# A two-layer pool and short-convolution encoder on eight cores: blocks of at most 512 tokens, tanh gates, norm roots by power, and a moved output projection

### What is the reference?

```python
def encoder_layer(x, ...):
    h = rmsnorm(x, g_pre_mix)
    u = h @ w_in                       # columns: pool | B | C | V | gate_a | gate_b, 1024 each
    y_a = multiscale_pool_branch(u_pool, pool_w, pool_scale)     # windows 2, 4, 8, 16
    y_b = b_gate * depthwise_conv3(c_gate * v)
    m = sigmoid(ga) * y_a + sigmoid(gb) * y_b
    x = x + rmsnorm(m @ w_out, g_post_mix)
    f = rmsnorm(x, g_pre_ffn)
    hid = silu(f @ w_ffn_gate) * (f @ w_ffn_up)                  # 2816 wide
    x = x + rmsnorm(hid @ w_ffn_down, g_post_ffn)
    return x

def rmsnorm(x, g):
    return x * rsqrt(mean(x * x) + EPS) * g
```

### What does the change do?

- The segment with overlap is cut into 4 blocks of 416 and one of 400 in place of 4 of 516, so there are 25 blocks in all; the first layer has 13.
- A sigmoid is 0.5 tanh(x/2) + 0.5, two ScalarE passes; silu is one pass, and VectorE multiplies once for it where it did twice.
- A norm's sum of squares is 4 to 6 matmuls (by the width) in which the data are the weights and the moving side is one column of ones. The result lies folded over the partitions, 4 or 6 values on each. VectorE divides and adds EPS, GpSimd raises to the power -0.5, and two DMAs on the sync engine's queue bring the root to DRAM and back onto all 128 partitions.
- The output projection of block p+1 comes after 5 of the 22 steps of gate and up of block p; the first group of the mixer of block p+2 comes at their end; hf is made in a chain of its own, that starts with the down projection.
- The two projection buffers om_t and of_t are one, o_t. The partial sums for the pre-feed-forward norm go from VectorE to GpSimd.
- The diff also holds a way with seven products for eight (names with seven, gp, dp, job, hid_sum, hf_sum). Its constants are SEVEN_G = SEVEN_D = 99, and the blocks are 25, so none of it is run.

```diff
-BLK = 516
+BLK = 512
...
-                ws, a = [516] * 4, -PAD
+                ws, a = [416] * 4 + [400], -PAD
...
+def fold(w):
+
+    q = 4 if w <= 512 else 6
+    return w // q, q
...
-    def norm(self, name, p, w):
-        self.group("nm", name, p, n=halves(w), main=False)
-        self.counted("rstd", name, p)
+    def rstd_steps(self, name, p, w):
+
+        def root():
+            if name != "nd":
+                self.group("nm", name, p, main=False)
+            self.counted("rvar", name, p)
+            self.counted("rpow", name, p)
+
+        def away():
+            self.slot[name, p] = len(self.slot)
+            self.counted("rput", name, p, by="rput_" + ("pp" if name == "nd" else name))
+
+        def back():
+            self.rst_before[name, p] = self.rst_user.get(SHARE[name])
+            self.rst_user[SHARE[name]] = (name, p)
+            self.counted("rget", name, p, by="rget_" + ("pp" if name == "nd" else name))
+
+        return [root, None, away, None, back, None]
...
+        return (self.rstd_steps("wo", p, w) + [(lambda k=k: step(k)) for k in range(KC + 2)]
+                + [store, None] + self.rstd_steps("x2", p, w))
...
-        self.defer(40 if p else 8, self.chain_mix(p), ("m", p))
+        self.defer(16 if p else 8, self.chain_mix(p), ("m", p), first=True)
...
+        if p + 1 < NPH:
+            self.drain(("m", p + 1))
+            self.defer(0, self.chain_hf(p + 1), ("h", p + 1), first=True)
...
+    def beside(self, p):
+
+        if p + 1 < NPH:
+            self.w_out(p + 1)
...
+            if j == 4:
+                self.beside(p)
+        if p + 2 < NPH:
+            un = self.first_front(p + 2)
+            self.front_a(p + 2, 0, un)
+            self.front_b(p + 2, 0)
...
+        self.drain(("m", 0))
+        self.defer(0, self.chain_hf(0), ("h", 0))
...
+        self.drain(("h", 0))
...
         self.gate_up(0)
-        self.w_out(1)
         self.down(0)
...
             self.gate_up(p - 1)
-            self.w_out(p)
...
+                        for i in range(q):
+                            mm = e.matmul(ps[0:m, b * 512 + i:b * 512 + i + 1], lhsT=sumt[SHARE[name]][:, i:w:q],
+                                          rhs=ones[:, :], start=True, stop=True)
...
+                    if i == 1:
+                        act.wait_ge(sig_step, num[s] - 1)
+                        e.activation(out=tmp, in_=tmp, func=AF.Copy, bias=0.5, scale=0.5).then_inc(sig_step, 1)
...
+                    if what == "g":
+                        e.activation(out=tmp, in_=bank(what, p, c, w=ow), func=AF.Silu).then_inc(sig_step, 1)
+                    else:
+                        e.activation(out=tmp, in_=bank(what, p, c, w=ow), func=AF.Tanh, scale=0.5).then_inc(sig_step, 1)
...
-                    e.activation(out=sv(dst, halves(w)), in_=src, func=AF.Ln, bias=epst[:, 0:1],
-                                 scale=1.0 / D).then_inc(rstd_step, 1)
-                    act.wait_ge(rstd_step, q - 1)
-                    e.activation(out=dst, in_=dst, func=AF.Exp, scale=-0.5).then_inc(rstd_step, 1)
...
+                elif kind == "rpow":
...
+                    e.tensor_tensor(out=rp[at][0:m, 0:q], in0=rv[at][0:m, 0:q], in1=nhalf[0:m, 0:q],
+                                    op=ALU.pow).then_inc(powed, 1)
...
+                elif kind == "rput":
...
+                    sp.wait_ge(powed, num["rpow", name, p])
+                    e.dma_start(out=roots[v, 0:m * q].rearrange("(m q) -> m q", q=q),
+                                in_=rp[at][0:m, 0:q]).then_inc(root_out[at], 16)
+                elif kind == "rget":
...
+                    sp.wait_ge(root_out[at], 16 * num["rput", name, p])
...
+                    e.dma_start(out=rst[SHARE[name]][:, 0:w],
+                                in_=roots[v:v + 1, 0:w].to_broadcast([128, w])).then_inc(root_in[at], 16)
```

More of the change, by code:

```diff
@@ L59, with third, jobs_of @@
 NPH = len(PH)
+N0 = sum(q[0] == 0 for q in PH)
 def halves(w):
     return 1 if w <= 512 else 2
+def fold(w):
+    q = 4 if w <= 512 else 6
+    return w // q, q
+def third(kind, i):
+    return i % 11 % 3 if kind == "gu" else i // 2 % 3
+def jobs_of(p):
+    if 3 <= p <= 5:
+        gs = [("gs", 0, n) for n in range(NG) if n % 3 == p - 3]
+        ds = [("ds", 0, i) for i in range(NP) if i % 3 == p - 3]
+    elif 6 <= p <= 9:
+        gs, ds = [("gs", 1, p - 6)], [("ds", 1, p - 6)]
+    elif 10 <= p <= 13:
+        gs, ds = [("gs", 1, n) for n in (2 * p - 16, 2 * p - 15) if n < NG], []
+    else:
+        return []
+    if SEVEN_G > NPH:
+        gs = []
+    if SEVEN_D > NPH:
+        ds = []
+    rounds = []
+    while gs or ds:
+        first = ds.pop(0) if ds else gs.pop(0)
+        rounds.append([first] + ([gs.pop(0)] if gs else []))
+    return rounds
 class Order:
@@ L97, in __init__ @@
         self.sq_user = [None] * NSQ
-        self.waiting = []
-        self.todo = [(k, i) for k in ("vc", "gb", "od", "gu", "dd") for i in range(FULL[k])]
+        self.acc_before = {}
+        self.acc_user = {}
+        self.rst_before = {}
+        self.rst_user = {}
+        self.slot = {}
+        self.jobs = []
+        self.job_before = {}
+        self.waiting = []
+        self.credit = 0
+        self.tail = None
+        self.todo = [(k, i) for i in range(KC) for k in ("vc", "gb", "od")]
+        if SEVEN_G > NPH:
+            self.todo += [("gu", i) for i in range(JC)]
+        if SEVEN_D > NPH:
+            self.todo += [("dd", i) for i in range(KC)]
         self.converting = False
@@ L175, in issue, with take @@
         return True
-    def take(self, kind, *key, n=1):
+    def take(self, kind, *key, n=1, hold=False):
         b = self.bank_next
-        if b + n > 8:
-            b = 0
+        while b + n > 8 or any(b + h in self.open for h in range(n)):
+            b = (b + 1) % 8
         self.bank_next = (b + n) % 8
@@ L212, in run_step, with spend, tick @@
         if not it[1]:
-            self.waiting.pop(0)
+            self.waiting.remove(it)
+        return f is not None
     def drain(self, tag):
[L216 to L223, removed]
+        for it in [it for it in self.waiting if it[2] == tag]:
+            while it[1]:
+                self.run_step(it)
+    def spend(self, nmm):
+        self.credit = min(self.credit + nmm, 32)
         for it in self.waiting:
             it[0] -= nmm
+    def tick(self):
+        while self.credit >= 8:
+            self.credit -= 8
+            for it in list(self.waiting):
+                if it[0] <= 0 and self.run_step(it):
+                    break
     def take_sg(self, *user):
@@ L258, in prep_direct @@
         self.num["nd", p] = self.num["nd", p, KC - 1]
-        self.counted("rstd", "nd", p)
+        for f in self.rstd_steps("nd", p, PH[p][5] + 2 * PAD):
+            if f is not None:
+                f()
         for k in range(KC):
@@ L330, in gates, with run_tail @@
         self.counted("mix", p, c)
-        if c % 2 == 0:
+        if c % 2 == 0 or (SEVEN_G > NPH and c % 4 > 0) or (SEVEN_D > NPH and c % 4 == 3):
             self.convert("mix", p, c)
+    def run_tail(self):
+        if self.tail is not None:
+            f, self.tail = self.tail, None
+            f()
     def mixer(self, p):
         l = PH[p][0]
+        rounds = jobs_of(p)
+        loaded = []
         for c in range(KC + 1):
-            if c < KC:
-                self.front(p, c, self.load("vc", l, c, ("vc", p, c)))
+            if c >= 2 and c % 2 == 0 and rounds:
+                loaded = [self.job_load(job, s, p) for s, job in enumerate(rounds.pop(0))]
+            if 0 < c < KC:
+                un = self.load("vc", l, c, ("vc", p, c))
+                self.front_a(p, c, un)
+                if c == 1:
+                    self.run_tail()
+                if c % 2 == 1:
+                    for q in loaded:
+                        self.job_sum(q)
+                self.front_b(p, c)
+                if c % 2 == 1:
+                    for q in loaded:
+                        self.job_store(q)
+                    loaded = []
             if c > 0:
@@ L380, in step @@
                 self.put("y_add", p, k // 2)
-        return [first, None, None] + [(lambda k=k: step(k)) for k in range(KC)]
+        return self.rstd_steps("dn", p, PH[p][5]) + [(lambda k=k: step(k)) for k in range(KC)]
     def w_out(self, p):
@@ new lines, in gate_up_seven @@
+    def gate_up_seven(self, p):
+        l = PH[p][0]
+        x, y, z = {}, {}, {}
+        beyond = p + 2 < NPH
+        for n in range(NG + 1):
+            if n < NG:
+                x[n] = self.load("gx", l, n, ("gx", p, n))
+                self.take("gq", p, n, hold=True)
+                self.product("gp", 1, p, n, 4)
+            if n > 0:
+                self.take_sg("t3", p, n - 1)
+                self.counted("copy", "g", 3, p, n - 1, by="copy")
+                self.counted("add", "g", 22, p, n - 1, by="add")
+            if n < NG:
+                self.take("gr", p, n)
```

(146 more changed lines are left out.)

768 lines of the change are left out of this document (517 added, 251 removed).

### Where does the old version spend its time?

One profiled execution on the slowest core, in us unless ns is written; L12 is line 12 of the kernel. 1 busy time (PEld: TensorE's weight loads), 2 busy tenths in 40 slices (PEclk: granted clock), 3 DMA queues, 4 the chain that ended last, 5 costly groups with the idle time before them and its releaser, 6 DMA issues.

```text
span 5299.7 us, 93885 instructions; the slowest of 8 cores (5284.0 to 5299.7 us)
## 1 busy us (share of the span) xinstructions
PE 5179.0 (98%) x31463; PEld 3069.9 (58%) x31463; DVE 2974.7 (56%) x3934; ACT 2881.6 (54%) x4685; POOL 1366.3 (26%) x1164
## 2 busy tenths in 40 slices
PE   7999999999999999999999999999999999999998
PEld 4545545555455678888776555455454554555543
DVE  5546547466375564645546466475564654755633
ACT  4556455564554645545455555565555655656544
POOL 1332323213222132221322213222132132221221
PEclk9999999999999999999999999999999999999999
DMA  8899989897586775766646566466475664765644
GB/s 177 187 182 195 232 194 226 230 215 203 168 215 184 193 205 170 205 185 181 194 147 193 170 179 197 150 201 190 156 204 166 178 200 151 202 185 166 181 141 127
DMA packets 308325, 984.23 MB, mean 186 GB/s; under 512 B 30000, under 2 KB 42672, under 8 KB 305200
## 3 DMA queue, kind: packets, MB, share of 16 engines
q1 hardware_dynamic: 222272, 734.59, 44.1%
q0 software_dynamic: 47168, 146.69, 17.4%
q10 hardware_dynamic: 38416, 96.96, 6.3%
HBM read 943.72 MB, written 162.66 MB: 209 GB/s over the span
## 4 chain that ended last, share of the span: by engine, by line
PE 86%; DVE 6%; issue 4%; ACT 2%; DMA 2%; POOL 1%; DVEq 0%; SPq 0%; ACTq 0%; POOLq 0%
PE ps L831 33%; PE ps L788 30%; PE ps L847 16%; PE ps L815 6%; DVE hf_t L1258 1%; DVE tm L1131 1%; DVE of_t L1266 1%; DMA ring<-hgb 1%; DVE tm L1113 1%; POOL ac L1303 1%; DMA ring<-hod 0%; PE ps L870 0%; ACT sg L953 0%; ACT tm L937 0%; POOL x_t L1311 0%
## 5 line engine op out<-in xcount | busy, mean ns | idle before, releaser
L788 PE MATMUL ps<-hm_t,ring 128*128 128x258 bf16 (+4 forms) x13888 | 1946.3, 302 | 18.8 <-DVE sg L1157 9.4
L831 PE MATMUL ps<-hf_t,ring 128*128 128x512 bf16 (+1 forms) x9856 | 1840.1, 349 | 8.2 <-DVE hf_t L1258 6.6
L788 PEld LDWEIGHTS ps<-hm_t,ring 128*128 128x128 bf16 x13888 | 1350.5, 97 | 605.2 <-issue 28.1
L831 PEld LDWEIGHTS ps<-hf_t,ring 128*128 128x128 bf16 x9856 | 961.8, 98 | 875.5 <-issue 11.0
L847 PE MATMUL ps<-hid,ring 128*128 128x512 bf16 (+1 forms) x4928 | 931.0, 351 | 0.0
L1303 POOL TENSOR_TENSOR ac<-ac,sq 128x512 f32<-128x512 f32 (+3 forms) x420 | 511.9, 1219 | 1579.5 <-ACT sq L906 1566.9
L950 ACT ACTIVATE sg<-ps 128x512 f32<-128x512 f32 (+1 forms) x912 | 538.7, 591 | 619.3 <-PE ps L831 548.5
L1176 DVE TENSOR_TENSOR sg<-ps,sg 128x512 f32<-128x512 f32 (+1 forms) x528 | 365.5, 692 | 889.8 <-ACT sg L955 889.3
L847 PEld LDWEIGHTS ps<-hid,ring 128*128 128x128 bf16 x4928 | 484.6, 98 | 437.7
L953 ACT ACTIVATE sg<-sg,onef 128x512 f32<-128x512 f32 (+1 forms) x912 | 658.8, 722 | 86.3 <-ACT sg L950 2.7
L955 ACT ACTIVATE sg<-sg 128x512 f32<-128x512 f32 (+1 forms) x912 | 575.1, 631 | 85.4 <-ACT sg L953 2.6
(11 more groups left out here) (72 smaller groups left out, 2916.5 us busy)
## 6 DMA issues: line engine op xcount, KB each, us to landing
ring<-hgu SPq DMA_DIRECT2D x425, 512.0 KB, 4.0
ring<-hgb SPq DMA_DIRECT2D x154, 768.0 KB, 8.3
ring<-hdd SPq DMA_DIRECT2D x146, 704.0 KB, 4.6
ring<-hvc SPq DMA_DIRECT2D x169, 512.0 KB, 5.8
ring<-hod SPq DMA_DIRECT2D x178, 256.0 KB, 3.6
ring<-wcs SPq DMA_DIRECT2D x170, 256.0 KB, 5.9
ring<-wgu POOLq DMA_DIRECT2D x59, 512.0 KB, 12.7
yout<-x_t ACTq DMA_DIRECT2D x11, 2048.0 KB, 13.0
```

Of the source, the lines that this page charges most:

```text
L788: mm = e.matmul(pv(b, 1, w), lhsT=lhs, rhs=src[:, k, lo + h * w:lo + h * w + w], start=(k == 0), stop=(k == KC - 1))
L831: mm = e.matmul(pv(order.bank[kind, p, j] + h, 1, w), lhsT=wt(u, off + k * 128), rhs=hf_t[:, k, h * w:h * w + w], start=(k == 0), stop=(k ...
```

### How long did it take before?

| | |
|---|---|
| measured time, median of 3 | 5308.82 us (5303.74 to 5403.16) |
| profiled execution: its own time | 5301.29 us |
| its span (slowest core; others from 5284.0) | 5299.7 us |
| TensorE busy | 5179.0 us, 98% |
| VectorE busy | 2974.7 us, 56% |
| ScalarE busy | 2881.6 us, 54% |
| GpSimd busy | 1366.3 us, 26% |
| mean granted TensorE clock, each core | 0.992 to 0.993 |

### What was predicted before the run?

The prediction took TensorE to bound the kernel. From 5309 us it took 33 for matmuls, 40 for waits and 10 for the clock, and added 20 for exposed trips: about 5245 us, 8 times in 10 between 5190 and 5300.

### What happened to the run time?

The kernel now needs 9.2% more time.

The changed kernel is slower: 1.0916 times the kernel before, 95% interval 1.0887 to 1.0945. Its profiled execution took 5813.38 us with a span of 5811.7 us, where before had 5299.7.

A forecast was written before the change was run, and what follows sets the result against it.

The forecast's parts named there:

- TensorE bounds the kernel, and work off the other engines gains nothing: Whole kernel: TensorE busy 5179.0 of 5299.7 us, so shorter ScalarE and VectorE work gains almost nothing by itself.
- In steady state matmuls cover the two DMA trips: Norm roots' trips to DRAM and back: hidden behind matmuls in steady state, exposed only at the start and end.
- 20 us more for the exposed trips: First two norms, before the first gate and up, and the end: uncovered root trips add 20 us in all.
- About 40 us of waits taken away, and 10 from the clock: TensorE: later sums and earlier output projection remove about 40 us of waits; the clock gives back 10 us.
- 33 us from fewer and wider matmuls: Blocks replacing those of 516 tokens: same tokens, 40% fewer matmuls in that stage, an estimated 33 us less.
- The norms' matmuls come out even: Norm sums: a matmul of about 0.38 us becomes 4 to 6 weight loads with one column each, taken as even.
- The way to slower that the prediction named: Sync queue: root waits hold weight loads, about 1.5 us for each of 100 norms, near 5400 us; over 2% slower: 0.04.

### Why was the prediction wrong?

The main cause is the trip of every norm's root through DRAM. Added alone to the kernel before, it cost 351 us (5362 to 5713 us on one chip; 317 to 320 by other executions of the kernel before on that die); taken out of the changed kernel, with the root itself and its power left out and all places in the order kept, it gave 274 us back (5748 to 5474 us), or 343 if each is set against the kernel before on its own chip (455 - 112). The whole loss is 455 us. TensorE's 57 to 91 us of waits for late weights are a part of it that is mostly not the trip's: 40 to 81 us of them are there without it.

Point by point:

- **"TensorE bounds the kernel, and work off the other engines gains nothing" is not contradicted, and was not tried alone.** ScalarE went from 2881.6 to 1807.6 us busy, and every kernel that had this took longer than before, without the trip too (112 us).
- **"In steady state matmuls cover the two DMA trips" is the step that failed.** The prediction looked at whether there was other work for TensorE, which there was, and not at where in its fixed order the next sum stood. A round trip took 14 us where it was followed (4.5 us out, 9.2 back). From the power's end to the landing of the copy back, the 100 roots of the slowest core took 7.1 to 40.0 us, with a median of 20.8 in the first 1200 us and 11.7 after. Between the matmuls that close the two sums of a block lie 144 matmuls, in the case followed those of the narrowest block, of 400 tokens; the chain between them (root, trip, scaling, adding, squaring, summing) took 39 us where these took 25, and TensorE stood for 13.8. Waits for these sums were 191.7 us on the slowest core. With the second sum put 64 matmuls later, and nothing else changed, they fell from 182.7 to 26.0 us on one core of each kernel, and the time by 166 us, to 5582 us (by 235 if each is set against before on its own chip, 455 - 220).
- **The chain also holds up what stands behind it.** VectorE waited 407.6 us in all for the roots before the projections, and 153.2 us for those after the output projection; the hid products (silu of gate, times up), which free TensorE's banks, waited behind these steps. Without the trip TensorE's 33.8 us of waits for these products were gone. The Trainium skill (TensorE: Matmul & The Clock Gate, "Architectural detail: the array is 16× 32×32, not 1× 128×128") calls ScalarE's and VectorE's queues strictly first in, first out; the trace agrees: VectorE did nothing for 20.69 us ahead of one step that needed a root, made such a product 0.7 us after it, and TensorE had stood 9.74 us for that product.
- **"20 us more for the exposed trips" was mis-sized.** The first alone cost 41 us (first projection at 62.89 us, before at 21.95): for 26.5 us its store stood on the sync engine's queue behind stores of weights that had yet to land, and from its issue to VectorE's use of the root it was 12.6 us more. The trip put into the kernel before shows the same wait, 43.3 us. At the end the trip takes 7 us (5789.98 to 5797.08).
- **"About 40 us of waits taken away, and 10 from the clock" came out the other way.** TensorE is without a matmul for 474 us on a core near the median (5750.3 - 5276.5), before for 111 (5286.9 - 5176.0): 363 us more. The other 100 us between these two cores are in longer busy time (5276.5 - 5176.0). The mean granted clock fell from 0.993 to 0.966; by my estimate that is 5747.9 x 0.034 - 5292.9 x 0.007 = 158 us over these spans, a part of it while TensorE was idle anyway. It followed the waits: 0.63 during the wait of 13.8 us and 0.84 in the 16 us after, with TensorE busy all through those.
- **"33 us from fewer and wider matmuls" was too much.** The kernel before with blocks of 416 alone took 0 to 13 us less (5285 and 5298 us, against 5298). It waited 2 to 41 us for weights, where before had 0 to 10, and 9 to 12 us for sums instead of 33.
- **"The norms' matmuls come out even" was about right.** The one-column matmuls of after are 0.17 to 0.26 us each and 54 us in all, where the wide ones of before were 46.
- **The way to slower that the prediction named, a sync queue held by each root so that the weights come late, at 1.5 us a norm, had the right part of the change and the wrong mechanism.** The trip alone in the kernel before cost 351/96 = 3.7 us a norm, over twice that price, and TensorE waited for no weights in it. The changed kernel has 57 to 91 us of waits for weights on the four cores compared here, without the trip 40 to 81 us, the kernel before 0 to 10: they come mostly from other parts of the change. What the trip cost came through late sums and late hm (the normed input of the projections), which were not forecast, and on the queue it was the roots that waited for the weights' stores. A time over 2% slower was given 4%.

The rest: without the trip, with the adds of the pre-feed-forward sum back on VectorE and that sum 64 matmuls later, the kernel took 5372 us, 102 us less than without the trip alone (38 if each is set against before on its own chip, 112 - 74). So once the trip is gone, the tight place and GpSimd's adds are worth 38 to 102 us more; with the trip in place, the adds moved back alone gave 52 to 121. What is left, 74 us over the kernel before on the same chip (by one execution; another gave 111), goes with 70 us of waits for sums, where before had 33, and 41 to 91 us of waits for weights, where before had 0 to 10; its cause was not isolated. The smaller blocks bring some of the late weights; how much comes from the moved output projection, the slightly smaller ring or the order of conversions was not tried.

### What carries over to other kernels?

A step that goes to another engine or to DRAM is to be priced as a latency on its chain, and then set against the number of matmuls that the program puts between the two places where TensorE meets that chain, in the narrowest block and where DMA is busiest. Two small DMAs that depend on each other cost 7 to 18 us here; on a queue that also carries waiting bulk transfers they cost what stands ahead of them as well, up to 40 us. If a chain must grow, move the instruction that waits for it by as many matmuls in the same edit.

### What did the runs show of the hardware that was not expected?

- A 2 KB root needed 4.5 us to DRAM, at a DMA share of 0.57, and its copy back onto 128 partitions 9.2 us, at 0.86. The Trainium skill (DMA: Bandwidth & Descriptors, "Anatomy of one DMA — SWDGE (gpsimd) path") has a fixed cost of about 2 us for a DMA on GpSimd's path, most of it until the write is confirmed; these are on the sync engine's path, and the copies back landed in 3.6 to 14.0 us, median 6.4.
- GpSimd's power on 128 x 4 values took 1.03 us, little less than an add of 128 x 512 (1.16 us).
- A wait can cost more than itself: the wait of 13.8 us was followed by 16 busy microseconds at a clock of 0.84, another 2.6 us (16 x 0.16).
